# A mixer and mixture-of-experts block: transposed vectors, small products and mixed tiles in another order

## What was changed

The order of work is changed in six places. ScalarE waits for the transposed vectors behind the third unit's high part and not ahead of it. VectorE copies the transposed vectors ahead of the second unit's low part. TensorE transposes them behind the first tile and not the second, and makes the small products behind the sixth tile and not the fourth; their eviction and their transposes move back as well. At the last heads, ScalarE and VectorE split the first mixed tile ahead of the first unit of output weights.

```diff
--- before.py
+++ after.py
@@ -613,11 +613,12 @@
                 if c >= 2:
                     ac.wait_ge(s_cd, c - 1)
                 S.activation(csig[:, c % 2, :], conv[:, c, :], ACT.Sigmoid).then_inc(s_cs, 1)
-            ac.wait_ge(s_vecT, 1)
             ac.wait_ge(c_consts, 1)
             for i in range(NQK):
                 if i % 2 == 0:
                     w_high(i // 2 + 2)
+                if i == 0:
+                    ac.wait_ge(s_vecT, 1)
                 ac.wait_ge(s_pj, i + 1)
                 bank = channel_bank(i)[:, 0:T]
                 kind, c = TILES[i]
@@ -705,8 +706,8 @@
                 S.activation(dec[:, h % 3, 2 * P:3 * P], B[2 + h % 2][:, 2 * P:3 * P], ACT.Exp,
                              bias=agT[:, 0, 1, h:h + 1]).then_inc(s_ld, 1)
                 if h == H_LSTM - 1:
+                    mixed(0)
                     w_out_high(0)
-                    mixed(0)
                 if h == 5:
                     ac.wait_ge(s_yg, 1)
                     for t in range(TT):
@@ -833,9 +834,9 @@
                 ve.wait_ge(s_wh, t + 1)
                 V.tensor_tensor(unit(ringr, 0)[:, :, cols], unit(ring, 0)[:, :, cols], w_hi[0][:, :, cols],
                                 ALU.subtract).then_inc(s_wl, 1)
-            w_low(1)
             ve.wait_ge(s_vps, 1)
             V.tensor_copy(vecT[:, :], B[4][:, 0:NVEC]).then_inc(s_vecT, 1)
+            w_low(1)
             ve.wait_ge(s_vecT, 1)
 
 
@@ -933,7 +934,7 @@
                     ve.wait_ge(s_smh, 1)
                     V.tensor_tensor(small_lo[:, :, :], small[:, :, :], small_hi[:, :, :],
                                     ALU.subtract).then_inc(s_sml2, 1)
-                if i == 4:
+                if i == 5:
                     ve.wait_ge(s_smp, 1)
                     V.tensor_copy(smT, B[4][0:NS, 0:T]).then_inc(s_smc, 1)
                 if i == NCH + 11:
@@ -1014,8 +1015,8 @@
                 if NQK // 2 + 8 + h // 2 + 2 < 2 * N_IN:
                     w_low(NQK // 2 + 8 + h // 2 + 2)
                 if h == H_LSTM - 2:
+                    mixed_low(0)
                     w_out_low(0)
-                    mixed_low(0)
                 if h == 2:
                     ve.wait_ge(s_nfw, 16)
                     ve.wait_ge(s_par, 112)
@@ -1382,12 +1383,12 @@
                     first_tiles(i)
                 else:
                     by_channel(i)
-                if i == 1:
+                if i == 0:
                     pe.wait_ge(s_vec, 64)
                     E.transpose(B[4][:, 0:NVEC], vecs[:, :], ident[0:NVEC, 0:NVEC]).then_inc(s_vps, 1)
-                if i == 3:
+                if i == 5:
                     small_projections()
-                if i == 6:
+                if i == 8:
                     small_by_token()
             def gates_by_token():
```

## The computation

```python
xn = rms_norm(x, norm_mix_w)
proj = xn @ w_in                          # 1024 x 6688
z, xbc, dt, q, k, v, o, i, f = split(proj)
xbc = silu(causal_conv(xbc, conv_w, conv_b))   # four taps, per channel
y_ssm = rms_norm((ssd(xs, softplus(dt + dt_bias), -exp(a_log), B, C) + d_skip * xs) * silu(z), ssm_norm_w)
y_lstm = sigmoid(o) * rms_norm(mlstm(q, k, v, i + i_bias, f + f_bias), lstm_norm_w)   # 8 heads
h = x + concat(y_ssm, y_lstm) @ w_out     # 2048 x 1024
h2 = h + moe(rms_norm(h, norm_ffn_w))     # 32 experts, top 4, swiglu, 1024 wide
y = rms_norm(h2, norm_final_w)
```

## Where the time went without the edit

| what | before |
| --- | --- |
| median of 3 runs | 1190.98 us (1190.69 to 1194.04) |
| profiled execution | 1193.56 us, span 1191.8 us |
| TensorE matmul busy | 1117.1 us, 94% |
| VectorE busy | 333.6 us, 28% |
| ScalarE busy | 260.3 us, 22% |
| chain that ended last | TensorE 61%, DMA 33%, VectorE 3%, ScalarE 2% |
| loaded from memory | 441.02 MB, 371 GB/s over the span |

### Profiler output for the unedited kernel

The page is one execution under the profiler, slowest core; times in us unless marked ns, Lnnn a source line. Parts: engine busy times, 40 slices in busy tenths (PEclk is TensorE's granted clock), DMA queues, the critical chain, the costliest instruction groups (busy, mean ns, idle before and its releaser), DMA issues.

```text
span 1191.8 us, 13831 instructions
## 1 busy us (share of the span) xinstructions
PE 1117.1 (94%) x5737; PEld 558.3 (47%) x5737; DVE 333.6 (28%) x609; ACT 260.3 (22%) x406; POOL 24.0 (2%) x64
## 2 busy tenths in 40 slices
PE   8999999999999999999999999999999999998986
PEld 7999888784333333433333333333333333333322
DVE  5687555853111112221111111111111111111112
ACT  6574456630111111111101111111111111111102
POOL 2002001000000000000000000000000000000000
PEclk9999999999999999999999999999999999999999
DMA  8654444889999999999999999999999999999994
GB/s 260 233 191 142 141 142 139 320 321 414 423 430 428 426 427 429 427 427 428 428 426 428 427 427 429 428 427 426 429 428 426 428 426 428 428 427 427 429 422 172
DMA packets 50692, 442.95 MB, mean 372 GB/s; under 512 B 7741, under 2 KB 9865, under 8 KB 26314
## 3 DMA queue, kind: packets, MB, share of 16 engines
q1 hardware_dynamic: 50170, 440.78, 89.1%
q0 software_dynamic: 464, 1.31, 0.3%
HBM read 441.02 MB, written 1.05 MB: 371 GB/s over the span
## 4 chain that ended last, share of the span: by engine, by line
PE 61%; DMA 33%; DVE 3%; ACT 2%; issue 1%; DVEq 0%; SPq 0%; ACTq 0%
PE bank L1633 33%; DMA ring<-in_w_gate_up_dram 18%; DMA qk<-in_w_gate_up_dram 7%; PE bank L1293 5%; PE bank L1295 4%; PE bank L1294 4%; DMA vz<-in_w_gate_up_dram 4%; DMA spare<-in_w_gate_up_dram 4%; PE bank L1725 3%; PE bank L1626 3%; ACT conv L778 1%; PE bank L1699 1%; PE bank L1638 1%; PE bank L1693 1%; DVE ringr L1009 1%
## 5 line engine op out<-in xcount | busy, mean ns | idle before, releaser
L1633 PE MATMUL bank<-ring,conv 128*64 128x512 f32 x1248 | 279.5, 598 | 11.3 <-ACT conv L778 9.3
L1169 DVE TENSOR_SCALAR conv<-bank 128x512 f32<-128x512 f32 x32 | 22.1, 692 | 699.6 <-PE bank L1633 699.6
L1633 PEld LDWEIGHTS bank<-ring,conv 128*64 128x64 f32 x1248 | 86.7, 137 | 181.3 <-issue 166.0
L1633 PE MATMUL bank<-ring,au 128*64 128x512 f32 x608 | 136.7, 596 | 22.3 <-DMA ring<-in_w_gate_up_dram 22.3
L774 ACT ACTIVATE conv<-conv 128x512 f32<-128x512 f32 x32 | 20.1, 630 | 488.6 <-DVE conv L1169 488.6
L1293 PE MATMUL bank<-ringr 128*128 128x256 f32 (+1 forms) x304 | 97.7, 321 | 0.0
L1633 PEld LDWEIGHTS bank<-ring,au 128*64 128x64 f32 x608 | 41.7, 137 | 114.1 <-issue 74.2
L781 ACT ACTIVATE conv<-bank 128x512 f32<-128x512 f32 x31 | 18.5, 597 | 223.1 <-PE bank L1633 223.1
L1725 PE MATMUL bank<-conv,x 64*128 64x512 f32 x256 | 63.6, 615 | 0.8 <-DVE conv L1231 0.8
L829 DVE TENSOR_TENSOR ringr<-ring,ringr 128x2048 fp32r<-128x2048 f32 x25 | 57.5, 2300 | 20.1 <-ACT ringr L597 20.1
L1293 PEld LDWEIGHTS bank<-ringr 128*128 128x128 f32 x304 | 58.1, 191 | 3.5
(11 more groups left out here) (317 smaller groups left out, 1231.1 us busy)
## 6 DMA issues: line engine op xcount, KB each, us to landing
ring<-in_w_gate_up_dram SPq DMA_DIRECT2D x76, 2048.0 KB, 40.2
ring<-in_w_down_dram SPq DMA_DIRECT2D x39, 2048.0 KB, 41.2
vz<-in_w_gate_up_dram SPq DMA_DIRECT2D x13, 2048.0 KB, 41.1
xy<-in_w_gate_up_dram SPq DMA_DIRECT2D x13, 2048.0 KB, 41.5
qk<-in_w_gate_up_dram SPq DMA_DIRECT2D x13, 2048.0 KB, 43.0
ring<-in_w_in_dram SPq DMA_DIRECT2D x12, 2048.0 KB, 8.5
spare<-in_w_gate_up_dram SPq DMA_DIRECT2D x12, 2048.0 KB, 41.6
xy<-in_w_down_dram SPq DMA_DIRECT2D x6, 2048.0 KB, 40.6
```

What stands on the lines that cost most here:

```text
L1169: V.tensor_scalar(gmin, hg[:, :], LIMIT, None, ALU.min).then_inc(s_g, 1)
L1633: ins = mm(bank[hf * SL:(hf + 1) * SL, :], lhsT[hf], rhs[hf], start=start, stop=stop)
```

## On the chip

Change in run time: -0.45%.

The changed kernel took 1186.62 us (median of 5 runs, 1185.75 to 1188.33), the kernel before 1191.1 us beside it (5 runs, 1190.69 to 1194.04). The ratio over all runs is 0.9955, 95% interval 0.9939 to 0.9971: 0.3 to 0.6% faster (the two medians alone give 0.9962). The profiled execution has a span of 1184.8 us, against 1191.8 us.

The account below looks back on a forecast made before the run. TensorE was taken to set the pace in the mixer's projections, expert weight loads behind it. Terms 3.5 + 1.7 - 0.1 = 5.1 us took 1190.98 to 1185.9 us, range 1183.3 to 1189.3 us.

Parts of the forecast that it names:

- The wait of 3.50 us: TensorE's idle time ahead of the small products, waiting for VectorE's rounding of small weights; claimed to go, gaining 3.5 us.
- about 2 us: Spare time claimed for the next low parts, with the small products standing ahead of the seventh tile.
- The clock that fell behind the wait: Granted clocks of 0.90 and 0.53 in two 3 us windows after TensorE's wait; 1.7 us lost, claimed to go.
- The vectors' delay of the second unit: VectorE's 0.24 us vector copy delays the second unit's low part about 1.4 us, to 18.8 us; 0.1 us lost.
- ScalarE's 4.53 us wait for the vectors: ScalarE's wait in the mixer; claimed to cost TensorE nothing directly, an earlier start giving only margin.
- The mixed tile first at the last heads: Last heads: the lstm product's 0.67 us wait goes, the next of 0.44 us grows as much; net zero.
- Time gained in the mixer: Expert weights stream starts when TensorE releases mixer buffers, so mixer gains should reach the end almost whole.
- 414 to 434 GB/s: Rate read off the page from about 265 us on, behind the mixer, with DMA share near full.

## Review

### Why the prediction was right

The main cause: the small products were placed where TensorE had to idle for VectorE's low part of the small weights, and moving them behind two more tiles gives TensorE work for that time. With that move alone the kernel took 1186.44 us against 1191.78 us, ratio 0.9955, which is also the ratio of the whole change (1186.62 us against 1191.1 us). With that move alone taken back out of the changed kernel it took 1190.02 us; what is left of the gain there is told under ScalarE's wait below.

- *The wait of 3.50 us goes and does not come back elsewhere.* Right. No wait of TensorE is left between 20 and 60 us. The low part that the tile behind the small products needs ended at 29.44 us and TensorE came to that tile at 33.30 us, 3.9 us of margin where about 2 us were forecast. With the small products moved alone it was 2.7 us (30.51 to 33.20 us); the rest is the earlier vectors.
- *The clock that fell behind the wait is part of the price, 1.7 us.* Right in kind, the size a little high. It was taken from two windows of 3 us (0.90 and 0.53), as if products at the lower clock took twice as long. They start 0.213 us apart where they start 0.115 us apart otherwise, a factor of 1.86, and the last slow one (0.21 us where 0.12 us is usual) belongs to the tile behind. Measured on the small products it is 4.26 - 2.74 = 1.52 us. Nine useless products ahead of the small ones kept the clock at 1.00, cut them to 2.76 us and brought a load issued at 203.80 us to 202.22 us, 1.58 us earlier, with no earlier start of the small products: 1189.7 us against 1191.78 us. The Trainium skill, "TensorE: Matmul & The Clock Gate", "What's actually happening", describes a gate with two levels, 1.2 and 2.4 GHz, where activity releases the throttle. The trace agrees on two levels: the granted clock falls from 1.00 to 0.53, which is close to the lower one, and the fifteen small products behind the fall are spaced wider by that factor of 1.86.
- *The vectors' delay of the second unit costs 0.1 us.* Not seen. The low part ended at 18.77 us, as forecast (18.8), and TensorE began to use it at 19.04 us without a wait. The small move alone issued its last load of output weights at 198.56 us and the whole change at 198.64 us, a difference too small to assign.
- *ScalarE's 4.53 us wait for the vectors costs TensorE nothing directly; an earlier start only gives margin.* Missed for the kernel before, right for the changed kernel, so the sum did not suffer. In the kernel before the wait held back ScalarE's high part, with it VectorE's low part and convolution, and behind these the subtraction of the small weights for which TensorE waited. With the small products at their old place and the vectors early, that subtraction began at 26.87 instead of 27.87 us, TensorE's wait was 2.60 instead of 3.50 us and the last load of output weights came at 202.80 instead of 203.80 us. The two gains do not add: moving the small products leaves no wait for the vectors to shorten.
- *The mixed tile first at the last heads gives nothing.* Right. Alone it gave a ratio of 0.9999 (0.9989 to 1.0008). The wait of 0.67 us went and the next one grew by 0.86 us, from 0.44 to 1.30 us, because the weights' low part that follows on VectorE ended no earlier. Between the load ahead of the two waits and the one behind them the swap gave 0.06 us.
- *Time gained in the mixer reaches the end almost whole.* Right. The issue at 203.80 us came 5.16 us earlier and the one at 280.28 us 5.20 us earlier; the experts' last loads came 4.82 us earlier (1140.45 to 1135.63 us). From 270 to 1150 us the loads run at 427 GB/s, so the stream of expert weights sets the pace and starts that much sooner. The forecast read 414 to 434 GB/s there; the highest value in the page's row is 430. The Trainium skill, "DMA: Bandwidth & Descriptors", "Where 436 GB/s comes from", gives about 358 GB/s as the limit of HBM for each core, half of what a stack delivers, and has loads from HBM bound by it, and 435 GB/s as the ceiling of the fabric. With this one core in use the loads here run well above the first and near the second, and the measurement decides.

The sum was 3.5 + 1.7 - 0.1 = 5.1 us. On the traces the two parts are 3.50 + 1.52 = 5.02 us, against the 5.16 us that the load moved. The rest closes by counting from start to start: the wait is 3.66 us from where the next product would have begun (24.68 us) to 28.34 us, the slow first product behind the small ones costs 0.09 us, and the execution of the changed kernel was 0.12 us later up to the wait: 3.66 + 1.52 + 0.09 - 0.12 = 5.15 us. The medians differ by 4.5 us and the ratio's interval spans 3.5 to 7.3 us (0.29 to 0.61% of 1191.1). The profiled spans differ by 7.0 us: 4.8 us are there at the experts' last loads, and the other 2.2 us come behind them, where only the kernel before shows a lower clock (0.76 and 0.90 from 1160 to 1170 us).

### What to carry to other kernels

Look for the engine that sets the pace idling on a small side product, and put that product behind work whose inputs are already there. Price such a wait by the work behind it too: compare the spacing of its matmuls with the same ones elsewhere, since a wait listed as 3.50 us cost about 5.2 us here. Look also at what stands ahead of the awaited operation on its own engine: the subtraction here takes 0.42 us and was late only for its place in VectorE's order. Moving it forward there is another remedy, which no run here tried. Before counting a removed wait as a gain, look whether the next wait on the same engine is for a chain that does not move; if so, the time only changes its place.

### What the runs showed of the hardware

The same wait costs different amounts in different executions. Behind about 3.5 us of idle time the small products took 4.26 us in one execution and 5.13 us in another, at granted clocks of 0.90 and 0.53 against 0.53, 0.50 and 0.83 in the windows from 27 us on (the second had only the order of the mixed tile changed, far behind this place). In the first the clock fell after nine of the 24 products, in the second all 24 were slow. Behind 2.60 us of idle time the clock also fell, and the small products took 4.35 us (27.34 to 31.69). Behind the 1.48 us that the filling left it did not.

There is a second such place, in the router stage. In the kernel before the window from 261 to 264 us shows a clock of 0.58, in the changed one two windows from 255 us on show 0.76 and 0.68. With the idle time filled, and with the small products put back, it stayed at 1.00 there. That was worth over a microsecond: between the down loads issued at 258.14 and at 271.76 us lie 13.62 us before, and between the same ones 12.26 us with the idle time filled (256.60 to 268.86) and also with the small products put back (257.12 to 269.38). It was an accident of these executions as far as the runs tell, since neither edit touches that stage; each kernel has one trace. So the times of these two runs, 2.1 and 1.8 us below the kernel before, may hold some of it beside the 1.58 and 1.00 us by which the load ahead of that stage moved.

The kernel before ranged from 1189.26 to 1193.88 us over 22 runs, and clock falls that come and go are a likely part of that. The three runs with the highest mean granted clock (0.997) took 1189.26 to 1189.66 us, and the three at 0.993 took 1192.81 to 1193.88 us. Where in those runs the clock fell is not known.
